# Both later LayerNorms of a two-layer decoder step rearranged, with the last one's statistics taken on four token quarters

## The chip, the cores and the metric

The kernel runs on one core of a Trainium2 chip. The metric is the device time of one launch in microseconds (us), the median of the runs shown. The engines are TensorE (PE), VectorE (DVE), ScalarE (ACT), GpSimd (POOL) and SyncE (SP), which issues all transfers.

## The reference

Two layers run over 512 prompt tokens and 64 sample tokens (8 sequences of 8), with 1024 channels. Layer 0 mixes by a gated depthwise convolution, layer 1 by gated dilated attention in three groups with caches. Each layer ends in

```
x <- LayerNorm(ALPHA * x + mixer(x)),  ALPHA = (2 * DEPTH) ** 0.25, DEPTH = 2
mu = mean(x); var = mean((x - mu) ** 2); y = (x - mu) * rsqrt(var + 1e-5) * g + b
```

The mean and variance are over the 1024 channels of one token. The outputs are y of prompt and sample, the new keys and values, the caches moved on by eight rows, and the convolution's state. All values are fp32.

## The kernel before, in words

Channels lie on the 128 partitions in 8 chunks (KC), tokens along the free dimension: first the 64 sample tokens (NS), then the 512 prompt tokens, 576 in all (NT). Each fp32 product is made of three faster ones of a high and a low part: act_hi with w_hi, act_lo with w_hi, act_hi with w_lo. A unit is 128 output channels with its weights of 128x1024. SyncE loads a unit to `landing`; ScalarE writes w_hi, and VectorE (up to the first units of layer 1) or GpSimd (afterwards, line 1341) writes w_lo. `tok(x)` is the 576 columns of PSUM pair x; SPLIT, 320 columns, is where a 576-column product is divided between two banks (lines 590 and 591).

The order on each engine is written out by hand, with counting semaphores between the engines. Sums over channels are products with a matrix of ones, and they leave the same sum on every partition.

The **first norm** of the change ends layer 0. Eight output units (N_OUT0 + m) leave a product in PSUM; `residual(m)` adds ALPHA times act_hi and act_lo in two VectorE operations (lines 1543 and 1546), `shift_chunk` adds a per-token shift taken from chunk 0 (line 1551), ScalarE squares (line 1180), and `add_chunk` and `add_square` add up chunks and squares on VectorE. TensorE sums over the partitions (lines 698 and 699). Then follow the mean out of PSUM (line 1196), the mean's square (1609), the variance (1613), the root (1198), the reciprocal (1617), and for each chunk k: `take_mean` (1602), `out_scale` (1606), ScalarE's affine operation twice (1201 for act_hi, 1203 for the full value), and the low part (1400), which signals y_split. TensorE takes the first four units of layer 1 together, chunk by chunk, as y_split comes.

Layer 1 is four groups of heads. After the last, a **tail** runs: eight output units of 24 products of 512 columns each, in two halves (`prompt_half`, line 986), between the sample's last key and value tiles (`tiles`, lines 749 and 803) and the sample's output products (`sample_unit`, line 998). A ring of five slots holds the tiles. `own_heads(hg, bh)` (line 1685) takes the sample's result out of PSUM and has to be done before the next set of value tiles writes there. `prompt_residual(m)` (lines 1830 and 1833) and the running sum x_all (line 1839) follow each unit.

The **last norm** starts when x_all holds all eight chunks: TensorE sums it (line 1028), ScalarE takes the mean out (1311), VectorE centres eight chunks (1872), ScalarE squares each (1316), TensorE sums each square (1034), then come root (1318), reciprocal (1883), eight scalings (1895), eight affine operations (1329), and a store for each chunk (558). The sample's own norm, of 64 tokens, goes through its steps in between (lines 1875 to 1898, 1321 to 1333), and its store comes last (560).

## Time and profile before

| | us |
|---|---|
| median of 3 runs | 1165.04 (1163.79 to 1168.33) |
| the profiled execution | 1174.37 |
| its span | 1172.5 |
| TensorE busy in the span | 1103.2 (94%) |
| VectorE, ScalarE, GpSimd busy | 529.3, 410.6, 224.5 |

The span is from the first to the last event of the profiled execution. Busy shares are averages over stages that differ; the two norms are short stretches of them. A row of a timeline has the start, the length, the engine, the line, the operation and its operands, and in brackets how long the engine had been idle and what ended that.

### The profile page before, as it was taken

To read this page: it belongs to the slowest core of one execution; us is meant where nothing else is said; L and a number is where in the kernel's file an instruction comes from. 1 tells how busy PE (TensorE), PEld (TensorE's weight loads), DVE (VectorE), ACT (ScalarE), POOL (GpSimd) and SP (SyncE) were. 2 spreads that over 40 slices of the span, in tenths; PEclk is the share of its full clock that TensorE was granted. 3 is DMA by queue.
4 is the path that set the end of the run, shared out by engine and by line. 5 is a ranking of instruction groups with operands and counts; after the bars stand their busy time and mean duration, and the time that the engine had idled before them with its cause. 6 is when DMAs were issued, how large, how long until landed. Compare 5 with 4: busy or idle time off the path is not lost.

```text
span 1172.5 us, 26171 instructions
## 1 busy us (share of the span) xinstructions
PE 1103.2 (94%) x11314; PEld 979.2 (84%) x11314; DVE 529.3 (45%) x1455; ACT 410.6 (35%) x832; POOL 224.5 (19%) x109
## 2 busy tenths in 40 slices
PE   7999999996999999999999999999999999998994
PEld 7778888996999988898888989888898888876572
DVE  5897898899022043324015233310703511465336
ACT  5646475435332341323213223322422422341005
POOL 1100100002232321321221222222222212231100
PEclk9999999998999999999999999999999999999897
DMA  8988889980699999989889999899998988969883
GB/s 300 298 262 287 277 277 369 376 334 19 232 381 407 371 386 353 374 331 362 323 327 420 346 373 359 315 356 357 363 388 327 382 303 336 391 224 352 321 306 118
DMA packets 72818, 380.57 MB, mean 325 GB/s; under 512 B 12160, under 2 KB 16128, under 8 KB 70016
## 3 DMA queue, kind: packets, MB, share of 16 engines
q1 hardware_dynamic: 72704, 378.90, 87.7%
q8 instruction: 89, 1.46, 0.5%
q14 instruction: 25, 0.20, 0.1%
HBM read 352.66 MB, written 192.21 MB: 465 GB/s over the span
## 4 chain that ended last, share of the span: by engine, by line
PE 84%; DMA 10%; DVE 3%; ACT 2%; issue 1%; ACTq 0%; DVEq 0%
PE pairA L580 11%; PE pairB L580 10%; PE pairA L581 9%; PE pairB L581 8%; PE pairA L590 5%; PE pairB L590 5%; DMA ring<-k_tiles 5%; DMA ring<-v_tiles 5%; PE pairA L591 4%; PE pairB L591 4%; PE pairC L803 3%; PE pairB L986 3%; PE pairC L625 3%; PE pairC L749 2%; PE pairC L832 1%
## 5 line engine op out<-in xcount | busy, mean ns | idle before, releaser
L1341 POOL TENSOR_TENSOR w_lo<-landing,w_hi 128x1024 fp32r<-128x1024 f32 x84 | 201.5, 2399 | 749.6 <-ACT w_hi L1049 609.6
L1049 ACT ACTIVATE w_hi<-landing 128x1024 fp32r<-128x1024 f32 x82 | 86.6, 1056 | 424.3 <-PE pairB L581 204.4
L1723 DVE COPY v_nat<-pairA 128x512 f32<-128x512 f32 x12 | 8.3, 691 | 245.8 <-PE pairA L872 245.8
L580 PE MATMUL pairA<-act_hi,w_hi 128*128 128x320 f32 x304 | 99.3, 327 | 0.0
L580 PE MATMUL pairB<-act_hi,w_hi 128*128 128x320 f32 x304 | 98.4, 324 | 0.0
L580 PE MATMUL pairA<-act_hi,w_lo 128*128 128x320 f32 x304 | 95.6, 314 | 0.0
L580 PE MATMUL pairA<-act_lo,w_hi 128*128 128x320 f32 x304 | 95.6, 314 | 0.0
L580 PE MATMUL pairB<-act_lo,w_hi 128*128 128x320 f32 x304 | 95.2, 313 | 0.0
L580 PE MATMUL pairB<-act_hi,w_lo 128*128 128x320 f32 x304 | 95.0, 313 | 0.0
L581 PE MATMUL pairB<-act_hi,w_lo 128*128 128x256 f32 x304 | 85.8, 282 | 1.9 <-issue 1.9
L581 PE MATMUL pairA<-act_lo,w_hi 128*128 128x256 f32 x304 | 86.2, 283 | 0.0
L581 PE MATMUL pairA<-act_hi,w_hi 128*128 128x256 f32 x304 | 86.2, 283 | 0.0
L581 PE MATMUL pairA<-act_hi,w_lo 128*128 128x256 f32 x304 | 86.1, 283 | 0.0
L581 PE MATMUL pairB<-act_hi,w_hi 128*128 128x256 f32 x304 | 85.8, 282 | 0.0
L581 PE MATMUL pairB<-act_lo,w_hi 128*128 128x256 f32 x304 | 85.7, 282 | 0.0
L1077 ACT ACTIVATE prod<-u_in,vec_sb 128x64 f32<-128x64 f32 x248 | 62.2, 404 | 25.1 <-DVE res L1435 23.7
L580 PEld LDWEIGHTS pairA<-act_hi,w_hi 128*128 128x128 f32 x304 | 57.9, 191 | 9.0 <-issue 7.6
L580 PEld LDWEIGHTS pairB<-act_hi,w_hi 128*128 128x128 f32 x304 | 57.3, 189 | 6.5 <-issue 6.5
L581 PEld LDWEIGHTS pairB<-act_hi,w_lo 128*128 128x128 f32 x304 | 58.5, 192 | 2.1 <-issue 2.1
L803 PE MATMUL pairC<-ring,p_col 128*32 128x256 f32 x832 | 55.0, 389 | 4.9 <-DMA ring<-v_tiles 4.8
L581 PEld LDWEIGHTS pairA<-act_hi,w_hi 128*128 128x128 f32 x304 | 59.1, 194 | 0.0
L581 PEld LDWEIGHTS pairA<-act_hi,w_lo 128*128 128x128 f32 x304 | 59.0, 194 | 0.0
(450 smaller groups left out, 2792.6 us busy)
## 6 DMA issues: line engine op xcount, KB each, us to landing
kept<-cache SPq DMA_DIRECT2D x64, 2040.0 KB, 15.9
landing<-w_units SPq DMA_DIRECT2D x120, 512.0 KB, 10.6
ring<-k_tiles SPq DMA_DIRECT2D x104, 512.0 KB, 7.7
ring<-v_tiles SPq DMA_DIRECT2D x104, 512.0 KB, 6.4
kept<-cache SPq DMA_DIRECT2D x16, 2016.0 KB, 13.5
u_rep<-u_in SPq DMA_DIRECT2D x32, 262.0 KB, 4.8
kept<-cache SPq DMA_DIRECT2D x8, 960.0 KB, 13.9
kv_new<-kT SPq DMA_DIRECT2D x24, 288.0 KB, 8.8
```

The source lines that it names most:

```text
L580: pe.matmul(tok(s, 0, SPLIT), lhs, x[:, k, 0:SPLIT], start=first, stop=last)
L581: mm = pe.matmul(tok(s, SPLIT, NT), lhs, x[:, k, SPLIT:NT], start=first, stop=last)
L590: pe.matmul(tok(out, 0, SPLIT), lhs, x[:, k, 0:SPLIT], start=first, stop=last)
L591: return pe.matmul(tok(out, SPLIT, NT), lhs, x[:, k, SPLIT:NT], start=first, stop=last)
L625: mm = pe.matmul(C[g * IB:(g + 1) * IB, 512:512 + SEQ], bands[:, j % 2, g, m, :], u_rep[:, g, SH * m:SH * m + SEQ], start=m == 0, stop=m = ...
L749: mm = pe.matmul(S[32 * b:32 * b + 32, cols], q_row[:, t, ch, b, :, :].rearrange("p h q -> p (h q)"), keys(ch, b), start=first and ch == 0 ...
L803: mm = pe.matmul(C[32 * b:32 * b + 32, at:at + 2 * P], p_col[:, t, 32 * b:32 * b + 32], ring[:, (hg * TILES_HG + tt) % RING, b * 2 * P:(b ...
L832: mm = pe.transpose(T[:, at:at + P], probs[:, u % HELD, at:at + P], ident[:, :])
L986: mm = pe.matmul(unit_bank(m), w[:, s, k * P:(k + 1) * P], x, start=k == 0 and q == 0, stop=k == KC - 1 and q == 2)
L1049: act.activation(w_hi[:, m % 2, :], landing[:, m % LAND, :], ACT.Copy).then_inc(hi_done, 1)
L1077: act.activation(prod[:, :, w], u_in[:, j, US + w * NB:US + w * NB + NS], ACT.Copy, scale=vec[:, j, w:w + 1]).then_inc(prod_done, 1)
L1341: return pool.tensor_tensor(dst, src, hi.bitcast(F32), ALU.subtract)
```

## The change

First norm:
- For chunks 6 and 7 the residual is begun ahead of the product: `late_base` makes ALPHA times act_hi and act_lo plus the shift, and `late_residual` adds the product.
- ScalarE squares the mean out of PSUM straight to `rstd`; its table for the root is loaded ahead of the last square. TensorE's sum of the square of chunk 6 moves ahead of the sum of chunk 7.
- For chunk 0, variance, root, reciprocal, scale, affine operation and low part go in two token pieces, of 320 and of 256 columns. The full affine value comes from VectorE, to `sq`. TensorE multiplies the two pieces one after the other.

Last norm:
- For m = 1 to 7 ScalarE writes ALPHA times act_hi (`base_high`), VectorE adds ALPHA times act_lo (`prompt_base`) and a shift taken from chunk 0 (`shift_base`), so `prompt_residual(m)` is one addition of the product. Squares are of the shifted values, added up by VectorE (`add_ln_square`) during the tail; the variance is the mean square less the squared mean.
- The second half of unit 7 comes after all products of the sample, and is itself cut in two, with the sums of the sample's norm between and behind.
- `quarter_sums` places the sums of four token quarters of 128 on four strips of 32 partitions. Variance, root and reciprocal work on 128 columns, and four products with a broadcast column of the identity spread the result to bank A, from which `ln_scale` reads it.
- VectorE takes the mean off chunks 0 to 3, GpSimd off chunks 4 to 7. The sample's affine operations all go to ScalarE, ahead of the prompt's, and its store goes first.

```diff
+    sp.wait_ge(sample_out, SAMPLE_STEPS)
+    sp.dma_start(o["yT"][:, :, 0:NS], ys[:, :, :]).then_inc(y_stored, 16)
     for k in range(KC):
         sp.wait_ge(ln_act, k + 1)
...
     out_sum_of(3, sg[:, 1, :], True, False)
+    pe.wait_ge(out_sq, KC - 1)
+    out_sum_of(3, sq[:, (KC - 2) % 2, :], False, False)
     pe.wait_ge(out_cent, KC)
     out_sum_of(2, res[:, KC - 1, :], False, True).then_inc(out_sum, 1)
-    for k in (KC - 2, KC - 1):
-        pe.wait_ge(out_sq, k + 1)
-        mm = out_sum_of(3, sq[:, k % 2, :], False, k == KC - 1)
-    mm.then_inc(out_sqsum, 1)
+    pe.wait_ge(out_sq, KC)
+    out_sum_of(3, sq[:, (KC - 1) % 2, :], False, True).then_inc(out_sqsum, 1)
 
 
     for m in range(4):
         pe.wait_ge(w_split, LAND + N_IN1 + m + 1)
-    pe.wait_ge(out_part, KC)
+    pe.wait_ge(out_cent, KC)
     pe.wait_ge(out_var, 2)
-    for ks in (*((k,) for k in range(KC - 2)), (KC - 2, KC - 1)):
-        pe.wait_ge(y_split, ks[-1] + 1)
+    pe.wait_ge(out_mean, 1)
+    for lo_, hi_ in ((0, SPLIT), (SPLIT, NT)):
+        pe.wait_ge(y_split, 1 if lo_ == 0 else 2)
+        for m in range(4):
+            for q in range(3):
+                w = (hi_of(N_IN1 + m), hi_of(N_IN1 + m), lo_of(N_IN1 + m))[q]
+                x = (act_hi, act_lo, act_hi)[q]
+                pe.matmul(tok(m, lo_, hi_), w[:, 0:P], x[:, 0, lo_:hi_], start=q == 0, stop=False)
+    for ks in (*((k,) for k in range(1, KC - 2)), (KC - 2, KC - 1)):
+        pe.wait_ge(y_split, ks[-1] + 2)
...
+    def quarter_sums(bank, x, first, last):
+
+        for t in range(NCL):
+            mm = pe.matmul(bank[t * IB:(t + 1) * IB, 0:P], ones[:, 0:IB], x[:, t * P:(t + 1) * P],
+                           start=first, stop=last)
+        return mm
...
+        for half in range(2 if m < KC - 1 else 1):
...
+            if (m, half) == (1, 0):
+                pe.wait_ge(res_done, 1)
+                pe.matmul(DD[:, 512:512 + SEQ], ones[:, :], xs[:, 0, :], start=True, stop=True)\
+                    .then_inc(x_shift_sum, 1)
...
-    for m in range(LAND + 1):
-        sample_unit(m, (KC - 2, KC - 1))
-    pe.wait_ge(x_added, KC - 1)
-    pe.matmul(DD[:, 512:512 + SEQ], ones[:, :], x_all[:, :], start=True, stop=True).then_inc(ln_sum, 1)
-    for m in range(LAND + 1, KC):
+    for m in range(KC):
         mm = sample_unit(m, (KC - 2, KC - 1))
-    mm.then_inc(proj_done, 1)
-    for k in range(KC):
-        pe.wait_ge(ln_sq, k + 1)
-        pe.matmul(A[:, 0:SEQ], ones[:, :], sq1[:, k % 2, :], start=k == 0, stop=k == KC - 1).then_inc(ln_sqsum, 1)
+    mm.then_inc(sample_part, 1)
+    pe.wait_ge(x_shift_ready, 1)
+    pe.wait_ge(x_added, KC - 2)
+    pe.matmul(DD[:, 512:512 + SEQ], ones[:, :], x_all[:, :], start=True, stop=False)
+    quarter_sums(C, x_all[:, :], True, False)
+    pe.wait_ge(ln_sq_added, KC - 2)
+    quarter_sums(A, std1[:, :], True, False)
+    prompt_half(KC - 1, 1, (4, 5))
     pe.wait_ge(sample_out, 4)
-    pe.matmul(A[:, 512:512 + NS], ones[:, :], y_norm[:, 0, :], start=True, stop=True).then_inc(ln_sum, 1)
+    pe.matmul(A[:, 512:512 + NS], ones[:, :], y_norm[:, 0, :], start=True, stop=True).then_inc(y_sum, 1)
+    prompt_half(KC - 1, 1, (6, 7))
     pe.wait_ge(sample_out, 8)
-    pe.matmul(A[:, 512 + NS:512 + 2 * NS], ones[:, :], y_norm[:, 2, :], start=True, stop=True).then_inc(ln_sqsum, 1)
+    pe.matmul(A[:, 512 + NS:512 + 2 * NS], ones[:, :], y_norm[:, 2, :], start=True, stop=True).then_inc(y_sqsum, 1)
+    pe.wait_ge(res_part, KC)
+    quarter_sums(C, xs[:, KC - 1, :], False, True).then_inc(ln_quarter_sum, 1)
+    pe.matmul(DD[:, 512:512 + SEQ], ones[:, :], xs[:, KC - 1, :], start=False, stop=True).then_inc(ln_sum, 1)
+    pe.wait_ge(ln_sq, KC)
+    quarter_sums(A, sq1[:, (KC - 1) % 2, :], False, True).then_inc(ln_sqsum, 1)
+    pe.wait_ge(ln_rstd, 1)
+    for t in range(NCL):
+        mm = pe.matmul(A[:, t * P:(t + 1) * P], ident[:, t * IB:t * IB + 1].to_broadcast([P, P]), rstd1[:, 0:P],
+                       start=t == 0, stop=True, skip_group_check=True)
+    mm.then_inc(ln_spread, 1)
...
+    load_table(ACT.Sqrt)
     out_square(7)
-    load_table(ACT.Sqrt)
     act.wait_ge(out_sum, 1)
+    act.activation(rstd[:, :], tok(2), ACT.Square, scale=1.0 / D).then_inc(out_mean_sq, 1)
     act.activation(neg_mean[:, :], tok(2), ACT.Copy, scale=-1.0 / D).then_inc(out_mean, 1)
-    act.wait_ge(out_var, 2)
-    act.activation(std[:, :], std[:, :], ACT.Sqrt, bias=vec[:, 0, V_EPS:V_EPS + 1]).then_inc(out_std, 1)
-    for k in range(KC):
-        act.wait_ge(out_scaled, k + 1)
+    for i, (lo_, hi_) in enumerate(((0, SPLIT), (SPLIT, NT))):
+        act.wait_ge(out_var, i + 1)
+        act.activation(std[:, lo_:hi_], std[:, lo_:hi_], ACT.Sqrt, bias=vec[:, 0, V_EPS:V_EPS + 1]).then_inc(out_std, 1)
+    for i, (lo_, hi_) in enumerate(((0, SPLIT), (SPLIT, NT))):
+        act.wait_ge(out_scaled, i + 1)
+        act.activation(act_hi[:, 0, lo_:hi_], res[:, 0, lo_:hi_], ACT.Identity, bias=vec[:, 0, V_B0:V_B0 + 1],
+                       scale=vec[:, 0, V_G0:V_G0 + 1]).then_inc(y_hi, 1)
...
+    def base_high(m):
+        act.activation(xs[:, m, :], act_hi[:, m, NS:NT].bitcast(F32), ACT.Copy, scale=ALPHA).then_inc(base_hi, 1)
...
+    act.wait_ge(res_part, 1)
+    base_high(1)
     exp_rows(HG - 1, 0)
+    act.wait_ge(x_shift_sum, 1)
+    act.activation(rstd1[:, :], DD[:, 512:512 + SEQ], ACT.Copy, scale=-1.0 / P).then_inc(x_shift_ready, 1)
+    for m in range(2, KC):
+        base_high(m)
     split_hi(N_OUT1, 0, 0, 3)
+    ln_square(0)
+    ln_square(1)
     split_hi(N_OUT1, 0, 0, 4)
     exp_rows(HG - 1, 1)
+    ln_square(2)
     for m in range(5, KC):
         split_hi(N_OUT1, 0, 0, m)
-    act.wait_ge(ln_sum, 1)
-    act.activation(neg_mean1[:, :], DD[:, 512:512 + SEQ], ACT.Copy, scale=-1.0 / D).then_inc(ln_mean, 1)
-    for k in range(KC):
-        act.wait_ge(ln_cent, k + 1)
-        if k >= 2:
-            act.wait_ge(ln_sqsum, k - 1)
-        act.activation(sq1[:, k % 2, :], xs[:, k, :], ACT.Square).then_inc(ln_sq, 1)
-    act.wait_ge(ln_sqsum, KC)
-    act.activation(std1[:, :], A[:, 0:SEQ], ACT.Sqrt, scale=1.0 / D, bias=vec[:, 0, V_EPS:V_EPS + 1])\
-        .then_inc(ln_std, 1)
-    act.wait_ge(ln_sum, 2)
+        ln_square(m - 2)
+    ln_square(6)
+    act.activation(warm[:, :], vec[:, 0, V_EPS:V_EPS + 1], ACT.Sqrt)
...
+    ln_square(7)
+    act.wait_ge(ln_quarter_sum, 1)
+    act.activation(x_all[:, 0:P], C[:, 0:P], ACT.Square, scale=1.0 / D).then_inc(ln_mean_sq, 1)
+    act.wait_ge(ln_sum, 1)
+    act.activation(neg_mean1[:, :], DD[:, 512:512 + SEQ], ACT.Copy, scale=-1.0 / D).then_inc(ln_mean, 1)
+    act.wait_ge(ln_var, 1)
+    act.activation(std1[:, 0:P], std1[:, 0:P], ACT.Sqrt, bias=vec[:, 0, V_EPS:V_EPS + 1]).then_inc(ln_std, 1)
+    act.wait_ge(sample_out, 11)
+    for k in range(KC):
+        act.activation(ys[:, k, :], ys[:, k, :], ACT.Identity, bias=vec[:, k, V_B1:V_B1 + 1],
+                       scale=vec[:, k, V_G1:V_G1 + 1]).then_inc(sample_out, 1)
     for k in range(KC):
         act.wait_ge(ln_scaled, k + 1)
         act.activation(xs[:, k, :], xs[:, k, :], ACT.Identity, bias=vec[:, k, V_B1:V_B1 + 1],
                        scale=vec[:, k, V_G1:V_G1 + 1]).then_inc(ln_act, 1)
...
+    pool.wait_ge(ln_mean, 1)
+    for k in range(4, KC):
+        pool.tensor_tensor(xs[:, k, :], xs[:, k, :], neg_mean1[:, :], ALU.add).then_inc(ln_cent_pool, 1)
...
+    def late_base(m):
+
+        dve.wait_ge(mid_split, KC)
+        dve.scalar_tensor_tensor(out=res[:, m, :], in0=act_hi[:, m, :].bitcast(F32), scalar=ALPHA,
+                                 in1=shift[:, :], op0=ALU.mult, op1=ALU.add).then_inc(late_part, 1)
+        dve.wait_ge(late_part, 2 * (m - LATE) + 1)
+        dve.scalar_tensor_tensor(out=res[:, m, :], in0=act_lo[:, m, :].bitcast(F32), scalar=ALPHA, in1=res[:, m, :],
+                                 op0=ALU.mult, op1=ALU.add).then_inc(late_part, 1)
+
+    def late_residual(m):
+        dve.wait_ge(late_part, 2 * (m - LATE) + 2)
+        dve.wait_ge(proj_done, N_OUT0 + m + 1)
+        dve.tensor_tensor(res[:, m, :], res[:, m, :], tok(m % 2), ALU.add).then_inc(out_cent, 1)
...
     shift_chunk(5)
     add_chunk(5)
+    late_base(6)
     add_square(4)
-    residual(6)
-    shift_chunk(6)
+    late_residual(6)
+    late_base(7)
     add_chunk(6)
     add_square(5)
-    residual(7)
-    shift_chunk(7)
+    late_residual(7)
...
+    def first_var(lo_, hi_):
+        dve.scalar_tensor_tensor(out=std[:, lo_:hi_], in0=tok(3, lo_, hi_), scalar=1.0 / D, in1=rstd[:, lo_:hi_],
+                                 op0=ALU.mult, op1=ALU.subtract).then_inc(out_var, 1)
+
+    def first_mean(lo_, hi_):
+        dve.tensor_tensor(res[:, 0, lo_:hi_], res[:, 0, lo_:hi_], neg_mean[:, lo_:hi_], ALU.add).then_inc(off_mean, 1)
+
+    def first_scale(lo_, hi_):
+        i = 1 if lo_ == 0 else 2
+        dve.wait_ge(out_std, i)
+        dve.reciprocal(rstd[:, lo_:hi_], std[:, lo_:hi_]).then_inc(out_rstd, 1)
+        dve.wait_ge(out_rstd, i)
+        dve.wait_ge(off_mean, i)
+        dve.tensor_tensor(res[:, 0, lo_:hi_], res[:, 0, lo_:hi_], rstd[:, lo_:hi_], ALU.mult).then_inc(out_scaled, 1)
+        dve.wait_ge(out_scaled, i)
+        dve.tensor_scalar(sq[:, 0, lo_:hi_], res[:, 0, lo_:hi_], vec[:, 0, V_G0:V_G0 + 1], vec[:, 0, V_B0:V_B0 + 1],
+                          ALU.mult, ALU.add).then_inc(first_ready, 1)
+
+    def first_low(lo_, hi_):
+        i = 1 if lo_ == 0 else 2
+        dve.wait_ge(y_hi, i)
+        dve.wait_ge(first_ready, i)
+        lo(act_lo[:, 0, lo_:hi_], sq[:, 0, lo_:hi_], act_hi[:, 0, lo_:hi_]).then_inc(y_split, 1)
...
+    dve.wait_ge(out_mean_sq, 1)
+    dve.wait_ge(out_sqsum, 1)
+    first_var(0, SPLIT)
+    first_var(SPLIT, NT)
     dve.wait_ge(out_mean, 1)
+    first_mean(0, SPLIT)
+    first_scale(0, SPLIT)
+    first_mean(SPLIT, NT)
+    first_low(0, SPLIT)
+    first_scale(SPLIT, NT)
     take_mean(1)
+    first_low(SPLIT, NT)
+    out_scale(1)
+    for k in range(1, KC):
         if k + 1 < KC:
+            take_mean(k + 1)
             out_scale(k + 1)
+        dve.wait_ge(y_hi, k + 2)
+        dve.wait_ge(y_ready, k)
...
+    def prompt_base(m):
+
+        dve.wait_ge(base_hi, m)
+        dve.scalar_tensor_tensor(out=xs[:, m, :], in0=act_lo[:, m, NS:NT].bitcast(F32), scalar=ALPHA,
+                                 in1=xs[:, m, :], op0=ALU.mult, op1=ALU.add).then_inc(base_done, 1)
...
+    def shift_base(m):
+        dve.wait_ge(base_done, m)
+        dve.tensor_tensor(xs[:, m, :], xs[:, m, :], rstd1[:, :], ALU.add).then_inc(base_shifted, 1)
...
+        dve.tensor_tensor(xs[:, m, :], xs[:, m, :], unit_bank(m), ALU.add).then_inc(res_part, 1)
...
     p_fill(hg, 1, A, 0)
     p_fill(hg, 1, A, 1)
     p_fill(hg, 1, A, 2)
+    for m in (4, 5):
+        prompt_base(m)
+        shift_base(m)
+    add_ln_square(3)
     own_heads(hg, 0)
...
     dve.wait_ge(sample_out, 7)
     dve.tensor_reduce(y_norm[:, 2, :], ys_sq.rearrange("p k n -> p n k"), mybir.AxisListType.X, ALU.add)\
         .then_inc(sample_out, 1)
+    prompt_residual(KC - 1)
+    dve.wait_ge(sample_out, 9)
+    dve.reciprocal(y_norm[:, 4, :], y_norm[:, 3, :]).then_inc(sample_out, 1)
+    dve.wait_ge(sample_out, 10)
+    dve.tensor_tensor(ys[:, :, :], ys[:, :, :], over(y_norm[:, 4, :]), ALU.mult).then_inc(sample_out, 1)
+
+    def ln_center(k):
+        dve.tensor_tensor(xs[:, k, :], xs[:, k, :], neg_mean1[:, :], ALU.add).then_inc(ln_cent, 1)
+
+    def ln_scale(k):
+        if k < 4:
+            dve.wait_ge(ln_cent, k + 1)
+        else:
+            dve.wait_ge(ln_cent_pool, k - 3)
+        dve.tensor_tensor(xs[:, k, :], xs[:, k, :], A[:, 0:SEQ], ALU.mult).then_inc(ln_scaled, 1)
+
+    dve.wait_ge(ln_mean_sq, 1)
+    dve.wait_ge(ln_sqsum, 1)
+    dve.scalar_tensor_tensor(out=std1[:, 0:P], in0=A[:, 0:P], scalar=1.0 / D, in1=x_all[:, 0:P],
+                             op0=ALU.mult, op1=ALU.subtract).then_inc(ln_var, 1)
+    dve.wait_ge(ln_mean, 1)
+    ln_center(0)
+    dve.wait_ge(ln_std, 1)
+    dve.reciprocal(rstd1[:, 0:P], std1[:, 0:P]).then_inc(ln_rstd, 1)
+    ln_center(1)
+    ln_center(2)
+    dve.wait_ge(ln_spread, 1)
     for k in range(KC):
+        ln_scale(k)
+        if k + 3 < 4:
+            ln_center(k + 3)
```

## Rows read from the trace of the kernel before

**Rows 1.** The head of the page.
```profile
span 1172.5 us, 26171 instructions
```

**Rows 2.** The chain of waits, 262 to 283: start, length, what.
```profile
270.39 3.77 DVE rstd L1617
...
277.62 0.61 PE pairA L590
...
278.44 0.27 PE pairA L590
```

**Rows 3.** Timeline of VectorE before the first norm.
```profile
242.62 0.76 DVE L1543 SCALAR_TENSOR_TENSOR res<-act_hi,pairA 128x576 f32<-128x576 f32 x1 [0.60 <-PE pairA L591]
...
257.81 0.75 DVE L1564 TENSOR_TENSOR sg<-sg,sq 128x576 f32<-128x576 f32 x1
```

**Rows 4.** Timeline of TensorE, 264 to 306.
```profile
264.71 0.81 PE L698 MATMUL pairC<-res,ones 128*128 128x320 f32 x2 [0.49 <-DVE res L1551]
...
282.76 0.31 PE L590 MATMUL pairA<-act_hi,w_hi_more 128*128 128x320 f32 x1
...
305.05 0.28 PE L591 MATMUL pairD<-act_hi,w_lo_more 128*128 128x256 f32 x1
```

**Rows 5.** Windows: length, busy PE, PEld, DVE, ACT, POOL, clock, DMA share, GB/s.
```profile
281.00:282.00 1.00, 1.00 (x7) 1.00 (x6) 1.00 (x2) 1.00 (x2) 0.00 (x0) 0.59 0.00 0
1113.24:1118.00 4.76, 4.76 (x13) 3.54 (x12) 0.00 (x0) 0.00 (x0) 0.00 (x0) 0.50 0.06 22
```

**Rows 6.** Timeline of SyncE, 225 to 420.
```profile
302.96 0.34 SPq L526 DMA_DIRECT2D kv_new<-kT  x1
```

**Rows 7.** The chain of waits, 1105 to 1172.
```profile
1113.24 5.11 PE pairB L986 x12
...
1135.52 5.55 PE pairB L986 x24
1141.07 3.52 PE pairD L998 x32
1144.59 0.93 PE pairD L1028 x2
...
1168.02 1.32 ACT ys L1333 x4
```

**Rows 8.** Waits of TensorE, 1045 to 1145: total, times, longest.
```profile
PE pairC L749 <- DMA ring<-k_tiles: 3.2, 5, 0.7
PE pairC L803 <- DMA ring<-v_tiles: 2.9, 3, 1.5
```

**Rows 9.** VectorE's groups by form, 1040 to 1173: busy, mean ns.
```profile
L1883 DVE RECIPROCAL rstd<-std 128x512 f32<-128x512 f32 x1 | 3.3, 3346 | 0.0
...
L1891 DVE RECIPROCAL y_norm<-y_norm 128x64 f32<-128x64 f32 x1 | 0.6, 553 | 0.0
```

**Rows 10.** Timelines of VectorE and TensorE in the tail.
```profile
1102.41 0.41 DVE L1685 TENSOR_TENSOR s_probs<-pairC,head_mask_sb 128x256 f32<-128x256 f32 x1
...
1105.74 0.64 PE L803 MATMUL pairC<-ring,p_col 128*32 128x256 f32 x8 [1.11 <-DMA ring<-v_tiles]
```

**Rows 11.** Timeline of ScalarE at the end.
```profile
1162.03 5.99 ACT L1329 ACTIVATE xs<-xs,vec_sb 128x512 f32<-128x512 f32 x8
```

**Rows 12.** Timelines of GpSimd and VectorE, 365 to 1080.
```profile
365.84 2.36 POOL L1341 TENSOR_TENSOR w_lo<-landing,w_hi 128x1024 fp32r<-128x1024 f32 x1 [11.53 <-ACT w_hi L1049]
...
367.94 0.69 DVE L1716 TENSOR_TENSOR res<-pairD,zT 128x512 f32<-128x512 f32 x1 [2.59 <-PE pairD L849]
...
1036.99 2.80 POOL L1341 TENSOR_TENSOR res_low<-res,mid_hi 128x512 fp32r<-128x512 f32 x2 [4.99 <-ACT mid_hi L1292]
...
1077.06 2.44 POOL L1341 TENSOR_TENSOR w_lo<-landing,w_hi 128x1024 fp32r<-128x1024 f32 x1 [11.44 <-ACT w_hi L1049]
...
1077.32 2.73 DVE L1839 TENSOR_TENSOR x_all<-x_all,xs 128x512 f32<-128x512 f32 x1
```

**Rows 13.** Transfers of the output y: time from issue to landing.
```profile
DMA to landing us min/median/max: 2.0/2.0/2.7
```

139 lines of the change are left out of this document (79 added, 60 removed).

## The prediction

> **What bounds the kernel now.** I read four views in this order. First the span, 1172.5 us [rows 1]. Then the chain of waits around each of the two norms, because there TensorE stands still: for the first from the last output product to the first product of the next layer, for the last to the end of the span. Then the timelines of VectorE and TensorE in those stretches, to see what is in order behind what. Last, VectorE beside GpSimd, since the change gives GpSimd work there.
>
> In the first norm the last output product ends at 262.1 and the next layer's first product begins at 277.62; a 576-column reciprocal of 3.77 us lies in the middle [rows 2]. VectorE is already late before it: it never rests from 242.6 on, and add_square(4) at 257.81 stands ahead of everything that belongs to chunks 6 and 7 [rows 3]. After the norm TensorE never rests either: chunk 1 of the four first units begins at 282.76, and from there 7 chunks of about 3.2 us each follow to 305.4 [rows 4]. That first chunk cost 5.14 us, since the clock was granted at 0.50 (1.2 GHz) until 281.8 [rows 5]. No transfer is issued there, and the queue is restarted by the store of the second unit's keys at 302.96, which waits for those products [rows 6]. So whatever TensorE gains in this norm moves the transfers as well, and the rest of the kernel follows.
>
> At the end, the last product (m = 7) ends at about 1141.2, the sample's remainder and the column sum at 1145.5, and ScalarE's last operation at 1169.3 [rows 7]. In the tail up to 1145 TensorE waits for DMA alone, 3.2 and 2.9 us [rows 8]: DVE and ScalarE have room, and what is moved ahead there is mostly hidden.
>
> **First norm, step by step.** The two residual operations of chunks 6 and 7 move ahead of the product's end, and the shift addition disappears into them. Counted, though, each chunk still has three operations, and VectorE is saturated. From add_square(4)'s old place at 257.81 I lay the new list end to end at the old pitches (0.67 us, 0.79 where one operation needs the one before): two for late_base(6), add_square(4), late_residual(6), two for late_base(7), add_chunk(6), add_square(5), late_residual(7) gives 6.4 us and an end at 264.2, against 264.66 before. The 1.5 us that seem saved are only 0.45. TensorE's five sums of 0.97 us start 0.7 later (the added chunk sum is later by as much) but run without the 0.49 us gap of before [rows 4]: out_sum at 266.9, out_sqsum at 267.9, as now. The square root's table is loaded at 262.5, in a pause of ScalarE.
>
> From there, in us: the squared mean by ScalarE ready at 267.6; variance of 320 columns 267.95 to 268.4; its root to 268.95; the reciprocal of 320 columns. The trace has 0.55 for 64 columns and 3.35 for 512 [rows 9], so 6.25 ns a column: 320 cost 2.15 and 256 cost 1.75. It ends at 271.2, the scale at 271.7, ScalarE's high half at 272.3, the low half at 272.85, and TensorE starts at 273.0, 4.6 us earlier than now. But the second part needs its own reciprocal, after the first's low half in VectorE's order: 272.8 to 274.55, scale, affine copy and take_mean(1) to 275.85, low half at 276.2, and chunk 1 (scale, two ScalarE operations, low half) at 279.3. Twelve 320-column products at the low clock are 3.2 us (0.27 each [rows 2]), twelve of 256 columns 2.6: done by 278.9. TensorE then waits for chunk 1 and begins it at 279.45 instead of 282.76. **Gain 3.3 us**, not 4.6. Chunks 2 to 7 keep VectorE's old pace (chunk 5 ready at 292, the last two at 295.4, each within 0.3 us of when TensorE now asks). If VectorE slips there, each us slipped is lost; if the clock returns no earlier than 281.8, chunk 1 costs 1.2 us more. Bounds 2.0 and 3.6.
>
> **Tail before 1135.** TensorE gets one more 512-column sum (0.93 [rows 7]) after the half (1, 0). It lies ahead of transfers for which TensorE waits 1.3 us in that unit (part of the 3.2 [rows 8]): free; without that cover, 0.93. ScalarE's six base_high (0.6 each) delay the split of unit 3 from 1062.1 to 1064.5, and unit 3 is asked for only at 1081.5: free. VectorE gets base, shift and square additions. Most fall in pauses, one set doesn't: after p_fill, four base operations and add_ln_square(3), 3.3 us, stand before own_heads(0), which goes from 1102.41 to 1105.7 and ends at 1106.1. The value tile that waits for it starts at 1105.74 now [rows 10]. **Cost 0.35 us.** Were those operations blocked by GpSimd as well (below), 2.4 us more.
>
> **The end.** Old times, plus that 0.35 at the close. Half (7, 0) ends at 1138.3; the sample's unit 7 and all eight remainders (1.38 and 3.52) bring TensorE to 1143.2. Sum of x_all 0.93; the quarter sums are 128 columns on four separate column strips, like the tiles of which eight rounds take 1.7 us, so 0.22 each: 1144.6. Products of k = 4, 5 to 1146.0, of 6, 7 to 1147.6. Meanwhile the sample chain: sum 1146.3, mean 1146.6, centre 1147.3, square 1147.95, reduction 1148.9. VectorE takes residual(7) only behind that reduction, so it starts 1.2 us after its product is ready: 1149.5. Then the quarter sum, the full sum to 1150.85, the mean out to 1151.5 (ln_mean); quarter variance and root in its shadow, 1151.8. This replaces eight centrings, eight squares with sums, table load and a 512-column root: ln_std at 1151.8 instead of 1156.1.
>
> Next, without GpSimd in the way: centre 0 to 1152.2, a 128-column reciprocal 0.95 (instead of 3.35) to 1153.2, the four spreading products. Nothing in the trace has this form; 64-column fp32 products take 0.23 each and four would be 0.9, at half clock 1.9: I take 1.1, because TensorE worked until 1151. It ends at 1154.35 behind centres 1 and 2. Then ScalarE's eight of 0.75 (5.99 for all [rows 11]) from the second scale on would end at 1161.7.
>
> But GpSimd's four means start at ln_mean too. Two 512-column operations took 2.80 us [rows 12]: 1.40 each. And VectorE's additions with both operands in SBUF stand still while GpSimd works: x_all at 1077.32 took 2.73 us and ended 0.55 after GpSimd did, where one with a PSUM operand inside a GpSimd operation took its plain 0.69 [rows 12]. All of ln_center is of the first kind; ln_scale reads its factor from PSUM bank A and is of the second. Alternating: centre 0 to 1152.2, GpSimd to 1153.6, centre 1 to 1154.25, GpSimd to 1155.6, centre 2 to 1156.25, scale 0 to 1156.9, centre 3 (behind GpSimd's third, 1157.6) to 1158.2, and seven scales from 1158.2. ScalarE's second operation begins at 1158.95 and the last ends at 1164.3; the sample's eight are done long before. With the 0.35, 1164.65, against 1169.34 now. The last transfer is now 2 KB a partition row, landing 2.0 us after issue at the median, and the sample's, at 2.7, is no longer last [rows 13]; with 0.4 to the end of the span, it closes at 1167.1. **Gain 5.4 us.** Bounds: 8.0 (no blocking), 4.3 (GpSimd first at ln_mean, so that centre 0 and the reciprocal wait too).
> The Trainium skill, SBUF — State Buffer, section "SBUF: two separate sides", says the pair of ports shared by VectorE and GpSimd is an exclusive lock: whoever starts first holds it for the instruction. By that the offload of four means speaks against itself, and the trace agrees, with the 2.73 against 0.69 above. By a rule of shared bandwidth instead, the sum would lie between 5.4 and 8.0.
>
> **Sum.** 3.3 + 5.4 = 8.7 us. The profiled execution took 1174.37 us with 1172.5 in its span; it should go to 1165.7. It is 9.3 over the median of 1165.04, so the difference is applied to that: 1165.04 - 8.7 = 1156.3.
>
> **Rivals.**
> 1. No blocking at the end (8.0 instead of 5.4): 1153.7. For it: a GpSimd operation may be put where VectorE reads PSUM. Against: [rows 12].
> 2. The low clock moves. From 1107.9 to 1118 the clock was at 0.50 [rows 5], after TensorE had waited for a tile: one half of a unit took 5.11 us [rows 7], where two together take 5.55 elsewhere, so 2.3 lost; the sample part and tiles of the 5.3 us before it ran at half speed too, about 2.6 more, 4.9 in all. With so_own and the tiles shifted, it can vanish (1151.4) or come a second time (1161.2). The profile has several such stretches, the position of which depends on what TensorE did shortly before.
> 3. The first norm's gain goes: VectorE late at chunks 5 to 7, held by GpSimd's weight splits, so that TensorE waits 2 us there: 1158.5; with all 3.3 gone, 1159.6.
> 4. Slower: VectorE late in the tail. The change puts some 27 two-SBUF-operand additions there instead of 15, and six GpSimd splits of 2.4 us may each hold one. If each of the last six units then waits 2.0 us for its row sums or a free bank, that is 12 us and the end is 3.3 slower: 1168.3. It decides from 8.7 us of waits for VectorE; now there are none, and VectorE is idle for 32 us before its residuals.
> 5. It does nothing measurable: the first norm gives nothing and the end is held by ScalarE anyway; 1162.
>
> **Chances.** Forecast 0.52, rival 1 0.10, rival 2 0.10 down and 0.07 up, rival 3 0.13, rival 5 0.05, rival 4 0.03. The range is from 1151.4 to 1160.0. About 0.5% (5.8 us) is what a measurement of this kernel can tell: faster than 1159.2 are the forecast, rivals 1 and 2 down and most of 3, 0.84; within 0.5% 0.13; slower 0.03.
>
> **What would show it.** First product of the next layer at 273, chunk 1 at 279.5, key store at 299.7. A wait of about 0.35 us for s_probs in the tail. Last residual right behind the sample's second reduction. Centrings of 2 us beside GpSimd's 1.4. ScalarE's last operation 4.5 us earlier, and no sample store at the end. Wrong if spreading costs over 2 us, if chunk 0 begins after 275, or if TensorE waits for VectorE between 1055 and 1135.

## The result, and the profile after

The changed kernel took 1160.98 us (median of 20 runs, 1151.61 to 1167.85); the kernel before, run beside it, 1165.83 us (20 runs, 1161.36 to 1170.94). The ratio is 0.9961, 95% interval 0.9944 to 0.9979: faster by 2.4 to 6.5 us, 4.85 between the medians. The prediction was 1156.3, a gain of 8.7, with a range up to 1160.0. The sign was right, the size was not. The changed kernel's profiled execution took 1158.23 us.

Both kernels differ from run to run by more than the change is worth, so one profile against one profile misleads. The profiled execution of before was 8.5 us over the median of its runs, that of after 2.8 under: the spans differ by 16.4 us, the medians by 4.85.

```profile
span 1156.1 us, 26280 instructions
```

I therefore read stretches, from one event to another, rather than times of day. For the first norm they are counted from VectorE's shift addition of chunk 4, which in before is the first of these rows; the second is its last low half:

```profile
254.21 0.75 DVE L1551 TENSOR_TENSOR res<-res,shift 128x576 f32<-128x576 f32 x1
...
294.53 0.76 DVE L1400 TENSOR_TENSOR act_lo<-res,act_hi 128x576 fp32r<-128x576 f32 x1 [0.76 <-ACT res L1203]
```

In the changed kernel that shift addition is at 255.15. First VectorE there (timeline; start, length, line, operation, idle time before and what ended it):

```profile
255.15 0.75 DVE L1644 TENSOR_TENSOR res<-res,shift 128x576 f32<-128x576 f32 x1
...
263.00 0.75 DVE L1651 TENSOR_TENSOR sg<-sg,res 128x576 f32<-128x576 f32 x1
...
270.24 2.14 DVE L1711 RECIPROCAL rstd<-std 128x320 f32<-128x320 f32 x1
...
274.04 1.75 DVE L1711 RECIPROCAL rstd<-std 128x256 f32<-128x256 f32 x1
...
285.07 3.00 DVE L1695 TENSOR_TENSOR res<-res,neg_mean 128x576 f32<-128x576 f32 x1
...
292.37 2.85 DVE L1699 TENSOR_TENSOR res<-res,rstd 128x576 f32<-128x576 f32 x1
...
296.98 0.76 DVE L1479 TENSOR_TENSOR act_lo<-res,act_hi 128x576 fp32r<-128x576 f32 x1 [1.10 <-ACT res L1257]
```

and TensorE in the same stretch:

```profile
263.90 0.78 PE L716 MATMUL pairC<-sg,ones 128*128 128x320 f32 x2 [0.84 <-DVE sg L1651]
...
268.39 0.59 PE L717 MATMUL pairD<-sq,ones 128*128 128x256 f32 x2
274.27 0.60 PE L754 MATMUL pairA<-act_hi,w_hi_more 128*128 128x320 f32 x1 [5.28 <-DVE act_lo L1479]
...
280.95 0.41 PE L608 MATMUL pairA<-act_hi,w_hi_more 128*128 128x320 f32 x1 [0.94 <-DVE act_lo L1479]
...
297.79 0.41 PE L608 MATMUL pairA<-act_hi,w_hi_more 128*128 128x320 f32 x1 [0.57 <-DVE act_lo L1479]
...
304.19 0.28 PE L609 MATMUL pairD<-act_hi,w_lo_more 128*128 128x256 f32 x1
```

The first product comes 19.12 us behind the shift, against 23.41 before [rows 2, 4]: 4.3 earlier. Chunk 1 begins at 25.80 against 28.55: 2.75 earlier. The last of the first products ends at 49.32 against 51.12: only 1.8 earlier. TensorE now waits twice for VectorE (0.94 us at chunk 1, 0.57 at chunks 6 and 7), and VectorE's last low half ends 42.6 behind the shift where it had ended 41.1 behind it.

In the tail, TensorE waits 1.51 us for own_heads, where in before it waited 1.11 us for the tile [rows 10], so 0.4 more (VectorE, then TensorE):

```profile
1098.61 0.42 DVE L1802 TENSOR_TENSOR s_probs<-pairC,head_mask_sb 128x256 f32<-128x256 f32 x1
```
```profile
1099.08 0.64 PE L829 MATMUL pairC<-ring,p_col 128*32 128x256 f32 x8 [1.51 <-DVE s_probs L1802]
```

At the end, VectorE, GpSimd, TensorE and ScalarE of the changed kernel:

```profile
1137.63 0.68 DVE L1972 TENSOR_TENSOR xs<-xs,pairB 128x512 f32<-128x512 f32 x1
...
1141.31 1.59 DVE L2054 TENSOR_TENSOR xs<-xs,neg_mean 128x512 f32<-128x512 f32 x1
1142.82 0.94 DVE L2070 RECIPROCAL rstd<-std 128x128 f32<-128x128 f32 x1
1143.69 2.56 DVE L2054 TENSOR_TENSOR xs<-xs,neg_mean 128x512 f32<-128x512 f32 x2
...
1141.09 6.27 POOL L1465 TENSOR_TENSOR xs<-xs,neg_mean 128x512 f32<-128x512 f32 x4 [25.66 <-ACT neg_mean L1400]
...
1143.82 2.08 PE L1084 MATMUL pairA<-rstd,ident_sb 128*128 128x128 f32 x8 [2.85 <-DVE rstd L2070]
...
1148.55 5.04 ACT L1409 ACTIVATE xs<-xs,vec_sb 128x512 f32<-128x512 f32 x7 [0.86 <-DVE xs L2061]
```

The last stretch is counted from the second product of the half (7, 0) of the last unit to the end of the span: it was 36.91 us, and now it is 31.84. GpSimd's first mean began 0.22 us ahead of centre 0, which then took 1.59 instead of 0.68. In another profile of the same kernel (the run after_again below) VectorE was first, by 0.02 us:

```profile
1143.06 0.68 DVE L2054 TENSOR_TENSOR xs<-xs,neg_mean 128x512 f32<-128x512 f32 x1
1143.66 0.95 DVE L2070 RECIPROCAL rstd<-std 128x128 f32<-128x128 f32 x1
...
1143.08 6.82 POOL L1465 TENSOR_TENSOR xs<-xs,neg_mean 128x512 f32<-128x512 f32 x4 [25.11 <-ACT neg_mean L1400]
...
1144.66 1.16 PE L1084 MATMUL pairA<-rstd,ident_sb 128*128 128x128 f32 x8 [1.95 <-DVE rstd L2070]
```

There the stretch is 30.15. From the start of that reciprocal both profiles need 13.27 us to the end, though the spread took 2.08 us in one and 1.16 in the other: two centrings of 2.56 together cover it either way.

What makes the one or the other first is in TensorE's last column sums, for the mean (L1079) and for the squares (L1020). In the changed kernel's first profile, with the variance behind them:

```profile
1138.72 1.66 PE L1079 MATMUL pairD<-xs,ones 128*128 128x512 f32 x2
1140.31 0.66 PE L1020 MATMUL pairA<-sq,ones 128*32 128x128 f32 x8
1141.10 0.29 DVE L2065 SCALAR_TENSOR_TENSOR std<-pairA,x_all 128x128 f32<-128x128 f32 x1 [1.24 <-PE pairA L1020]
```

and in after_again:

```profile
1141.24 1.13 PE L1079 MATMUL pairD<-xs,ones 128*128 128x512 f32 x2
1142.29 0.43 PE L1020 MATMUL pairA<-sq,ones 128*32 128x128 f32 x8
1142.86 0.29 DVE L2065 SCALAR_TENSOR_TENSOR std<-pairA,x_all 128x128 f32<-128x128 f32 x1 [0.47 <-PE pairA L1020]
```

In the first the granted clock fell to 0.50 in the middle of these sums (0.59 over the us from 1139, 0.50 from 1140 on); in the second it was 1.00 through all of them. The variance needs both sums and the mean only one, and VectorE takes the variance ahead of centre 0, so slow sums let GpSimd start first.

### The profile page after: what moved, and what is told of

It reads as the page before. It is cut to its first block, busy times and chain, and to the rows that moved or that the text cites. A ratio compares the mean times of both kernels' runs of the same rounds, so it can differ in the third digit from the quotient of the medians.

```text
span 1156.1 us, 26280 instructions
## 1 busy us (share of the span) xinstructions
PE 1092.7 (95%) x11342; PEld 970.6 (84%) x11342; DVE 530.4 (46%) x1467; ACT 416.6 (36%) x848; POOL 230.9 (20%) x113
## 4 chain that ended last, share of the span: by engine, by line
PE 77%; DMA 12%; DVE 6%; issue 2%; ACT 2%; ACTq 0%; DVEq 0%
PE pairA L598 11%; PE pairB L598 11%; PE pairB L599 8%; PE pairA L599 8%; DMA ring<-k_tiles 6%; DMA ring<-v_tiles 4%; PE pairA L608 4%; PE pairB L608 4%; PE pairC L829 4%; PE pairA L609 3%; PE pairB L609 3%; PE pairB L1012 3%; PE pairC L643 3%; PE pairC L775 2%; PE pairC L858 1%
## 5 line engine op out<-in xcount | busy, mean ns | idle before, releaser
L1417 POOL TENSOR_TENSOR w_lo<-landing,w_hi 128x1024 fp32r<-128x1024 f32 x84 | 201.7, 2401 | 742.7 <-ACT w_hi L1097 598.3
L1097 ACT ACTIVATE w_hi<-landing 128x1024 fp32r<-128x1024 f32 x82 | 86.6, 1056 | 403.2 <-PE pairB L599 202.8
L599 PE MATMUL pairB<-act_hi,w_lo 128*128 128x256 f32 x304 | 85.5, 281 | 0.0
L598 PEld LDWEIGHTS pairA<-act_hi,w_hi 128*128 128x128 f32 x304 | 57.0, 188 | 8.7 <-issue 7.7
L599 PEld LDWEIGHTS pairB<-act_lo,w_hi 128*128 128x128 f32 x304 | 58.3, 192 | 0.0
## 6 DMA issues: line engine op xcount, KB each, us to landing
kept<-cache SPq DMA_DIRECT2D x64, 2040.0 KB, 16.4
```

Source lines behind the costliest of these rows:

```text
L598: pe.matmul(tok(s, 0, SPLIT), lhs, x[:, k, 0:SPLIT], start=first, stop=last)
L599: mm = pe.matmul(tok(s, SPLIT, NT), lhs, x[:, k, SPLIT:NT], start=first, stop=last)
L1097: act.activation(w_hi[:, m % 2, :], landing[:, m % LAND, :], ACT.Copy).then_inc(hi_done, 1)
L1417: return pool.tensor_tensor(dst, src, hi.bitcast(F32), ALU.subtract)
```

## The experiments

Four sets of four, each on one chip with the kernel before beside it; ratios are to that one. The kernel before had medians there of 1170.65 (35 runs), 1170.35 (29), 1171.34 (23) and 1171.07 (31). Two theories at the start. **A**: every step is worth what the prediction says, and the shortfall is draw and measurement. **B**: one of the steps gives less, the first norm above all (rival 3). I come back to both at the end.

The edits come with the sections below.

| run | median us | ratio (95%) |
|---|---|---|
| e1_first_norm | 1166.45 | 0.9962 (0.9932 to 0.9992) |
| e2_last_norm | 1163.42 | 0.9951 (0.9923 to 0.9978) |
| e3_means_on_vectore | 1164.34 | 0.9964 (0.9933 to 0.9996) |
| e4_own_heads_first | 1162.61 | 0.9929 (0.9899 to 0.9960) |
| e5_keep_te_busy | 1165.96 | 0.9945 (0.9918 to 0.9972) |
| e6_splits_after_norm | 1167.93 | 0.9963 (0.9933 to 0.9993) |
| after_again | 1162.24 | 0.9947 (0.9921 to 0.9973) |
| before_again | 1181.68, one run | |
| e7_three_more_reciprocals | 1180.91 | 1.0078 (1.0047 to 1.0109) |
| e8_heads_and_residual_first | 1162.72 | 0.9919 (0.9889 to 0.9949) |
| e9_and_late_splits | 1162.29 | 0.9939 (0.9912 to 0.9965) |
| e10_first_norm_once_more | 1167.76 | 0.9970 (0.9944 to 0.9995) |
| e11_means_after_reciprocal | 1166.88 | 0.9953 (0.9919 to 0.9988) |
| e12_three_orders_mended | 1161.19 | 0.9908 (0.9876 to 0.9940) |
| e13_changed_kernel_third_draw | 1165.80 | 0.9958 (0.9934 to 0.9982) |
| e14_last_norm_alone_second_draw | 1165.82 | 0.9947 (0.9919 to 0.9975) |

### One part alone

e1 is the kernel before with the first norm's edits, e2 with all the others. e10 and e14 are the same two once more. The edit of e1, at its core:

```diff
+            late_base(6)
...
-            residual(6)
-            shift_chunk(6)
+            late_residual(6)
+            late_base(7)
...
-            out_scale(0)
+            first_scale(0, SPLIT)
+            first_mean(SPLIT, NT)
+            first_low(0, SPLIT)
+            first_scale(SPLIT, NT)
```

> The kernel before with the first norm's part of the change alone; the last norm and the tail as before. Theory A (the stretches add up: what the timelines of the two norms show passes through to the end): about 1.9 us faster, the stretch from the last output product to the last product of the four first units of layer 1 41.1 us instead of 43.0. Rival B (what is gained there is taken back in the attention stage, where transfers are 95% busy): no change within 0.5 us, with longer waits of TensorE for the ring's tiles between 300 and 1040. The prediction on record said 3.3.

> The kernel before with the last norm's and the tail's part of the change alone. Theory A: about 4.5 us faster (5.0 at the end, less 0.5 in the tail). Rival B (the end's gain is there, but the tail's extra work on VectorE and ScalarE makes TensorE wait more than the profile of the changed kernel shows): under 3 us faster. If A holds for both parts, the two together are 6.4, at the upper edge of the measured interval of 2.4 to 6.5.

> The first norm's part of the change alone, once more, on another draw of runs: the first time it was 0.9962 of the kernel before (0.9932 to 0.9992). Theory A (the part is worth the 1.8 us that the traces show between the shift of chunk 4 and the end of the first products): ratio 0.9985, between 0.997 and 1.000. Theory B (worth the 3.3 us of the prediction): 0.9972. Theory C (worth 4 us and more, as the first draw had it): 0.9965 or below.

> The tail and last norm's part of the change alone, on another draw: 0.9951 (0.9923 to 0.9978) the first time. Theory A (the two parts add up, first norm about 2 us and last norm about 5): 0.9955, and some 1.5 to 3 us slower than the changed kernel beside it. Theory B (the first norm's part is worth nothing once the last norm's is in): equal to the changed kernel beside it within 0.5 us.

e10 repeats e1, and e14 repeats e2. The two draws of each, weighted by their intervals, give 0.9967 +- 0.0019 for the first norm (3.9 us, give or take 2.3) and 0.9949 +- 0.0020 for the rest (6.0, give or take 2.3). Both parts are gains by their intervals, and both intervals hold the predicted terms. Times alone don't size the first norm. The runs of e1 and e10 had 36 and 34 us of low clock on the mean, those of the kernel before beside them 42 (twice the share by which the mean granted clock stays under 1, times the run), and within the runs of one kernel the time goes with it at 0.46 us for each us. How much of that difference the change makes is not shown. The traces of e1 and e10 say more; they are the same code. e1, timeline and then a window (length, busy PE, PEld, DVE, ACT, POOL, granted clock, DMA share, GB/s):

```profile
263.34 1.25 PE L716 MATMUL pairC<-sg,ones 128*128 128x320 f32 x2 [1.89 <-DVE sg L1604]
...
275.40 0.60 PE L754 MATMUL pairA<-act_hi,w_hi_more 128*128 128x320 f32 x1 [5.28 <-DVE act_lo L1432]
...
264.00:267.00 3.00, 3.00 (x8) 2.14 (x7) 2.79 (x3) 0.91 (x3) 0.00 (x0) 0.51 0.11 19
```

e10, the same three rows:

```profile
263.41 0.78 PE L716 MATMUL pairC<-sg,ones 128*128 128x320 f32 x2 [2.16 <-DVE sg L1604]
...
273.78 0.61 PE L754 MATMUL pairA<-act_hi,w_hi_more 128*128 128x320 f32 x1 [5.28 <-DVE act_lo L1432]
...
264.00:267.00 3.00, 3.00 (x14) 2.35 (x13) 2.87 (x3) 0.98 (x3) 0.00 (x0) 1.00 0.14 23
```

In e1 the clock was granted at 0.51 (the 1.2 GHz level) for 3 us in the middle of the norm's sums, and the first product came 20.81 us behind the shift of chunk 4; in e10 it stayed at 1.00, and it came 19.12 behind. To the end of the first products it was 50.83 and 49.31. With the old form it is 51.12, 50.71, 51.76 and 50.83 in four profiles (before, before_again, e2, e14). So where the low clock falls on the sums, most of this norm's gain is gone: 0.2 us is left on the mean of three such profiles.

Over all profiles: in 13 with the new first norm TensorE waited 0.69 to 2.48 us for the chunk sum sg ahead of the sums, and in four (e1, e5, e9, e11) the clock then fell in the sums. In the five with the old form it waited so once (1.38 in e2), and the clock fell there in none. The four had waited 1.89 to 2.10 us, but three others (2.16, 2.39, 2.48) kept the clock: the wait is seen with it, and I have not shown that it is the whole cause.

### GpSimd in the two norms

e3 leaves all eight centrings to VectorE:

```diff
-            pool.wait_ge(ln_mean, 1)
-            for k in range(4, KC):
-                pool.tensor_tensor(xs[:, k, :], xs[:, k, :], neg_mean1[:, :], ALU.add).then_inc(ln_cent_pool, 1)
...
-                if k + 3 < 4:
+                if k + 3 < KC:
                     ln_center(k + 3)
```

> The changed kernel with all eight centrings of the last norm on VectorE and none on GpSimd; the centring of chunk k + 3 follows the scale of chunk k. Theory A (GpSimd's work there blocks VectorE's centrings, so the offload gives back what it takes): last operation of ScalarE within 0.7 us of the changed kernel's, no centring longer than 0.7 us. Rival B (the offload saves four operations of 0.61 us): 2.4 us slower.

The stretch to the end was 30.52 us, against 30.15 with GpSimd's help: handing over four centrings of 0.61 us each is worth 0.37 us, since the three centrings that VectorE makes beside them take 3.71 us together (2.56 and 1.15) instead of about 1.9. The two behind the reciprocal took 1.22 in e3, 2.56 in the changed kernel. Where GpSimd's mean comes first, centre 0 loses another 0.91 us, and the handing over costs 0.5 us instead of gaining 0.4.

e11 holds GpSimd until the reciprocal is done:

```diff
             pool.wait_ge(ln_mean, 1)
+            pool.wait_ge(ln_rstd, 1)
```

> The changed kernel in which GpSimd's four means wait for the last norm's reciprocal as well. In the traces so far the stretch from the last output unit to the end came in two lengths, 30.15 and 31.8 us; in the longer one VectorE's first centring took 1.59 us, started together with GpSimd's first mean, and in the shorter one 0.68. Theory A (the first mean holds that centring, and the reciprocal behind it): the centring takes 0.68 in whatever state, and the stretch is 30.15 where it was that, and 30.9 where it was 31.8. Theory B (the longer stretch comes from the clock alone, by the spread's products): it stays at 31.8 in a trace that has TensorE at the low clock there, or the later means hold up the last scalings and it is above 31. Time: within 0.9 us of the changed kernel.

```profile
1154.60 0.68 DVE L2055 TENSOR_TENSOR xs<-xs,neg_mean 128x512 f32<-128x512 f32 x1
1155.20 0.95 DVE L2071 RECIPROCAL rstd<-std 128x128 f32<-128x128 f32 x1
...
1156.29 6.11 POOL L1466 TENSOR_TENSOR xs<-xs,neg_mean 128x512 f32<-128x512 f32 x4 [28.40 <-DVE rstd L2071]
...
1156.20 2.08 PE L1084 MATMUL pairA<-rstd,ident_sb 128*128 128x128 f32 x8 [1.95 <-DVE rstd L2071]
```

The clock was low from within the column sums on, and the spread took 2.08; yet centre 0 took 0.68, the stretch was 30.38, and from the reciprocal's start to the end it was 13.01 instead of 13.27. Theory A holds. The difference between 30.15 and 31.84 is the hold of centre 0 (0.91 us) and, for the other 0.8, the column sums of the last unit at the low clock ahead of it.

e6 moves two of ScalarE's weight splits, and with them GpSimd's low halves, behind the first norm:

```diff
-                if k in (3, 5):
-                    hi0(N_IN1 + 4 + (k - 3) // 2)
+            hi0(N_IN1 + 4)
+            hi0(N_IN1 + 5)
```

> The changed kernel with ScalarE's high parts of the units 4 and 5 of layer 1, and so GpSimd's low parts of them, moved behind the whole first norm. Theory A (the two GpSimd operations of 2.4 us hold VectorE's mean and scale at 285 and 292, and so cost TensorE its waits at chunks 6 and 7): no VectorE operation over 1 us between 275 and 298, and the stretch from the last output product to the last first-unit product 0.6 to 1.4 us shorter. Rival B (the slack was there anyway): the same stretch, or a later start of unit 4.

From the first product on no VectorE operation of the norm took over 0.8 us but the second reciprocal, TensorE's wait for chunks 6 and 7 was gone, and the first products ended 48.45 us behind the shift, not 49.32. In time it was no gain: 1167.93, against 1162.24 of the changed kernel beside it. Its runs had more low clock, 44 us each on the mean against 35, which at 0.46 us each would be 4. Whether the edit brings that or the draw did, this run doesn't tell; e12, which has the edit too, had 36.

### The clock, and where runs differ

e5 gives TensorE three 512-column sums whose result nobody uses, one ahead of the sample's second sum and two ahead of the spread (the cut shows the two):

```diff
             quarter_sums(A, sq1[:, (KC - 1) % 2, :], False, True).then_inc(ln_sqsum, 1)
+            for _ in range(2):
+                pe.matmul(B[:, 0:SEQ], ones[:, :], sq1[:, 0, :], start=True, stop=True)
```

> The changed kernel with three 512-column sums of no use on TensorE in the last norm: one while it waits for the sample's second reduction, two while it waits for the quarter's reciprocal. Theory A (the four spreading products took 2.08 us because the clock was granted at 0.50 there, after TensorE had mostly waited): the spread takes 1.1 us, and the stretch from unit 7's first half to the end is 1 us shorter than the changed kernel's 31.8. Rival B (2.08 us is the form's own cost): unchanged, or longer by the added sums.

The spread took 1.16 us and the stretch 30.16, the same as without idle sums where centre 0 came first. There was nothing to gain from the spread's clock, and its median (1165.96, beside 1162.24) shows no gain. In this profile the clock fell only 22.3 us into the stretch; whether the first of the three sums always keeps it up through the column sums, one profile doesn't tell.

> The changed kernel itself, on this chip, for comparison with the others of this call and for a second profile. If the stretches add up, 6 us faster than before; if the low-clock stretches of the tail are what decides, its tail is again without one and it is more than 6 us faster.

> The kernel before itself, for a second profile: is there a low-clock stretch in the tail again (two of two profiles with the old tail had one near 1100, none of four with the new tail)?

The long stretch between the norms (end of the first products to the first half-unit of the last phase) is untouched, yet it was 739.0 and 744.6 us in the two profiles of before, 732.9, 737.3 and 742.7 in three of after, and 743.2 in e4. Two things account for it. TensorE's waits for key and value tiles were 6.8 to 13.2 us in 18 profiles, 10.9 on the mean with the old form of the first norm and 10.5 with the new: its gain is not given back there. What is left when all waits are taken out goes with the low clock: 711.4 us with none of it, 714.0 to 714.5 with 6.8 us (six profiles), about 714.4 and 715.4 with 10.2 (two), 716.3 to 718.0 with 13.7 (eight), 718.5 with 17.1. That is about 0.4 us lost for each us at the low level. In the last phase before unit 7 it costs more. e11 had 17 us there, between:

```profile
1092.00:1098.00 6.00, 6.00 (x27) 5.43 (x24) 1.16 (x6) 0.00 (x0) 0.00 (x0) 0.50 0.81 297
1109.00:1118.00 9.00, 9.00 (x41) 6.96 (x38) 4.54 (x9) 0.00 (x0) 0.00 (x0) 0.50 0.52 186
```

and needed 96.4 us for that phase where the twelve others of the new form needed 85.5 to 88.0. Of the five profiles with the old form of the tail three had low clock there (89.4 us with 6.8 us of it, 91.3 and 92.7 with 10.2; 85.6 and 86.5 without it), of the new one only e11. Whether the new tail makes the low clock rarer is not shown by so few.

### Does time at the first norm pass through?

e7 is the kernel before with its 576-column reciprocal four times instead of once:

```diff
             dve.reciprocal(rstd[:, :], std[:, :]).then_inc(out_rstd, 1)
-            dve.wait_ge(out_rstd, 1)
+            for again in range(3):
+                dve.wait_ge(out_rstd, again + 1)
+                dve.reciprocal(rstd[:, :], std[:, :]).then_inc(out_rstd, 1)
+            dve.wait_ge(out_rstd, 4)
```

> The kernel before with three more of its 576-column reciprocals in the first norm, each waiting for the one in front of it, between the standard deviation and the scaling. One such reciprocal took 3.75 us in the kernel before, so the first product after the norm starts about 11.3 us later. Theory A (time put in or taken out at the first norm passes to the end one for one): 11.3 us slower, ratio 1.0097. Theory B (the time at the first norm is partly taken up by waits behind it, which is also why the change's gain there came out small): clearly less than 11.3, such as 5 to 8 us, ratio 1.004 to 1.007; the stretch in which it is taken up should then show in the windows behind the first norm.

```profile
271.29 3.75 DVE L1617 RECIPROCAL rstd<-std 128x576 f32<-128x576 f32 x1 [0.18 <-ACT std L1198]
275.07 11.33 DVE L1620 RECIPROCAL rstd<-std 128x576 f32<-128x576 f32 x3
```

11.33 us put in, 9.1 measured, 5.5 to 12.8. In its profile the first products ended 11.6 us later behind the shift than in before, and the waits for key and value tiles behind them were 9.0 us, against 9.5 in before: nothing was taken up there. Theory A fits, but the interval of the times holds theory B's 5 to 8 us too.

### Orders of the tail, and all together

e4 takes own_heads ahead of the base operations:

```diff
+            own_heads(hg, 0)
             for m in (4, 5):
                 prompt_base(m)
                 shift_base(m)
             add_ln_square(3)
-            own_heads(hg, 0)
```

> The changed kernel with own_heads(hg, 0) ahead of the four base operations and the square addition that the change put before it. Theory A (TensorE's 1.5 us wait for s_probs covers the wait for a tile's transfer of about 1.1 us that was there before): 0.35 to 0.5 us faster, the wait now put down to a transfer. Rival B (the wait is lost time in full): 1.5 us faster.

Its ratio of 0.9929 is the lowest of its set, 1.7 us below the e3 beside it; the last phase took 86.07 us against 86.01 there. TensorE's wait for s_probs is gone in all four profiles with this order (e4, e8, e9, e12), and what it then waits there is for a tile, 0.5 us or less. The median says more than the traces bear out; e4's runs had 36 us of low clock, e3's 40, and I take the rest for a draw.

e8 adds to that the residual of block 7 ahead of the sample's second reduction. With it TensorE takes the quarter sum of block 7 ahead of the sample's second sum, ScalarE the square of block 7 ahead of the sample's root, and TensorE makes two unused sums ahead of the spread, as in e5. e9 is e8 with e6's edit. The cut shows VectorE's part.

```diff
+            prompt_residual(KC - 1)
             dve.wait_ge(sample_out, 7)
             dve.tensor_reduce(y_norm[:, 2, :], ys_sq.rearrange("p k n -> p n k"), mybir.AxisListType.X, ALU.add)\
                 .then_inc(sample_out, 1)
-            prompt_residual(KC - 1)
```

> The changed kernel with two orders mended: own_heads ahead of the base operations of blocks 4 and 5, and the residual of block 7 with its quarter sum and square ahead of the sample tokens' second reduction; TensorE also makes two idle 512-column sums before the spread. Theory A (the chain of the last norm starts at the residual of block 7, which waited about a microsecond behind the sample tokens' reduction): the stretch from the last output unit to the end of the span is 29.1 us, against 30.15 in the changed kernel at full clock, and the spread takes about 1.1 us for its eight products. Theory B (something else sets the start of the centring): the stretch stays at 30.1 or above. In the time: 1.0 us below the changed kernel, and another 0 to 0.4 from own_heads, so a ratio to the kernel before of 0.995, give or take 0.0025.

> The kernel of the run beside it (own_heads and residual first), and ScalarE's two weight splits of units 4 and 5 are issued behind the first norm's scaling loop rather than inside it, so that GpSimd's low halves of them come after it too and VectorE's scalings are not held by it. Theory A (GpSimd's splits hold VectorE in the norm, and the time is worth its full length): the stretch from the start of the shift of chunk 4 to the end of the first products is 0.9 us shorter than in the run beside it, and the time is 0.9 us less. Theory B (later splits make the next units late by as much): the stretch is shorter but the one behind it longer, and the times agree within 0.3 us.

The stretch was 31.08 us in e8 and 31.07 in e9, not 29.1: theory B. The residual did start 1.1 us earlier, but the variance came only 0.06 us earlier against the end of the products, and GpSimd got in ahead of centre 0. TensorE's full sum (L1079) still stood behind the sample's second sum (L1078), which now waited for the reduction that the residual had pushed back; the sample's scaling on VectorE took the rest. TensorE, then VectorE and GpSimd:

```profile
1143.69 0.43 PE L1020 MATMUL pairC<-xs,ones 128*32 128x128 f32 x8 [0.85 <-DVE xs L1974]
1144.65 0.43 PE L1078 MATMUL pairA<-y_norm,ones 128*128 128x64 f32 x2 [0.53 <-DVE y_norm L2048]
1144.92 1.08 PE L1079 MATMUL pairD<-xs,ones 128*128 128x512 f32 x2
```

```profile
1142.95 0.69 DVE L1974 TENSOR_TENSOR xs<-xs,pairB 128x512 f32<-128x512 f32 x1 [0.56 <-PE pairB L1012]
...
1146.87 1.66 DVE L2056 TENSOR_TENSOR xs<-xs,neg_mean 128x512 f32<-128x512 f32 x1
1148.45 0.94 DVE L2072 RECIPROCAL rstd<-std 128x128 f32<-128x128 f32 x1
...
1146.71 6.28 POOL L1467 TENSOR_TENSOR xs<-xs,neg_mean 128x512 f32<-128x512 f32 x4 [25.75 <-ACT neg_mean L1402]
```

e12 is the changed kernel with the edits of e4, e6 and e11, and e13 the changed kernel unaltered beside it.

> The changed kernel with own_heads first, the weight splits of units 4 and 5 behind the first norm's loop, and GpSimd's means behind the reciprocal. Theory A (what the trace shows of each adds up): 0.9 us from the splits, 0.4 to 0.9 from the means, 0 to 0.4 from own_heads, so 1.3 to 2.2 us below the changed kernel beside it, ratio to the kernel before 0.992 give or take 0.003. Theory B (later splits are paid back behind the norm, as the run with them alone hinted): within 1 us of the changed kernel. No VectorE operation over 1.2 us between the first norm's products; stretch from the shift of chunk 4 to the end of the first products 48.4 us.

> The changed kernel itself on another chip. Its ratio to the kernel before was 0.9961 (0.9944 to 0.9979) and 0.9947 (0.9921 to 0.9973). Theory A (the change is worth 5 to 6.5 us, 2 to 3.5 less than predicted): 0.9945 to 0.9957. Theory B (the prediction's 8.7 us was right and the first draw a poor one): 0.9925.

e12's first products ended 48.46 us behind the shift, and its last stretch was 29.90 us. It is the fastest of the set, 0.9908, against 0.9958 of the changed kernel; the medians differ by 4.6 us where the traces explain 1.3 to 2.2. Its runs had 36 us of low clock on the mean, e13's 43, which at 0.46 us each is 3 more. That it is faster than the kernel before is shown, its lead over the changed one only as a tendency.

## Why the prediction was wrong

Three draws of the changed kernel (0.9961, 0.9947, 0.9958), weighted by their intervals, give 0.9957 +- 0.0012: a gain of 5.0 us, give or take 1.4. The predicted 8.7 (0.9925) is outside. Theory A of the start is out, and B holds for one term.

**The first norm, gain 3.3: the mis-sized term.** It measured 1.8 us in seven profiles with the splits where they were (49.1 to 49.5 behind the shift, against 51.1) and 0.2 in the three of them in which the low clock fell on the sums (50.8 to 51.1): 1.3 on the mean. Step by step: the first product came 4.3 earlier, where 4.6 was said, and chunk 1 2.75 earlier, where 3.3 was said. Behind chunk 1 another 0.95 us of the gain went. The step that failed is "Chunks 2 to 7 keep VectorE's old pace ... the last two at 295.4, each within 0.3 us of when TensorE now asks". VectorE's last low half came 1.5 us later behind the shift than before, and TensorE waited 0.57 us for chunks 6 and 7. Part of the 1.5 is that chunk 1 was already 0.5 later on VectorE. Part is that the centring of a chunk now stands directly ahead of its scaling, which needs it, at a pitch of 0.78 us instead of 0.67: six times 0.11 is 0.7, an estimate from the rows. The hold by GpSimd's splits (3.00 and 2.85 us, as 2.66 and 2.95 before) was there before too, but then VectorE was 3.5 us ahead of what TensorE asked for at chunks 6 and 7; now that lead was gone, and the hold was no longer free. Without it, in e6, 0.87 of the 0.95 us came back. That is rival 3's mechanism at 0.9 of its 2 us; the other 0.55 of the shortfall stood at chunk 1. (The 2 us of rival 3 give 1158.3, not the 1158.5 written there.)

What stands before it held: the last sum ended 13.83 us behind the shift, against 13.68 in before, so "as now" to 0.15 us. But the prediction did not ask what TensorE does meanwhile. It waits 0.69 to 2.48 us for add_chunk(6), ahead of all the sums, and in four profiles the low clock came in them, 1.7 us each time. No term had that, and rival 2 priced the low clock in the tail alone.

**The tail, cost 0.35: not contradicted.** TensorE waited 1.51 for s_probs where it had waited 1.11 for the tile. Without low clock that phase took 85.6 and 86.5 us in the old form and 86.6 on the mean of twelve in the new (85.5 to 88.0), so 0.6 more within a scatter of that size. Rival 4 with its 12 us has no support: the 1.51 is TensorE's one wait of over 0.25 us for VectorE in that phase.

**The end, gain 5.4 with that 0.35, so 5.75 in its stretch: right, and by its mechanism.** Of the eight profiles with this order of the centrings (after, after_again, e2, e4, e5, e6, e13, e14), four had 30.15 or 30.16 us and four 31.3 to 32.1, against 36.91: gains of 6.8 and of 4.8 to 5.6, 5.95 on the mean. Centrings were held by GpSimd, scalings were not. GpSimd's means took 1.57 us each, not 1.40. Who is first at ln_mean was left open between "Alternating" and the bound "GpSimd first". VectorE is first by 0.01 to 0.02 us or GpSimd by 0.2, and in all eight it goes with the clock: where GpSimd was first the clock had fallen 14.6 to 15.6 us into this stretch, within the last column sums, and where VectorE was first it fell at 17.7 or later. The mean lands on the forecast partly by luck. "Alternating" was priced at 5.75 and gave 6.8, since the three held centrings cost 3.7 us where its times have 4.35, and every second profile or so has the other case. The spread's price had no bearing, for centres 1 and 2 cover 2.08 us as well as 1.16; so the prediction's sign of being wrong, a spread of over 2 us, came up and meant nothing.

The Trainium skill (SBUF — State Buffer, "SBUF: two separate sides") calls the pair of ports that VectorE and GpSimd share an exclusive lock, held by whichever starts first for its whole instruction. This case's traces agree: three centrings beside GpSimd's means took 3.71 us, and the three in e3, without them, about 1.9.

**The sum.** By the traces 1.3 + 5.95 - 0.4 = 6.9 us; timed, 5.0 +- 1.4. Of the 3.7 that are missing from 8.7, 2.0 are the first norm's, the end gave 0.2 more, and some 1.9 stay open: the traces' 6.9 lies 0.5 above the upper end of the timed interval, and no run says why. The two parts alone sum to 9.9 +- 3.2, and e14, without the first norm's part, was as fast as e13 beside it (1165.82 and 1165.80), which is theory B of e14. Their one profile each has e13's first products 1.7 us earlier and its last stretch 1.1 us longer, since GpSimd was first in it. So the times by themselves don't add up better than that.

**Rival 2, the low clock moves**: its price was about right (10.2 us of low clock in the tail made 91.3 and 92.7 us of 86.5, so 4.8 and 6.2, where 4.9 was said), and so was the remark that its place depends on what TensorE did. What the prediction didn't have is that the change could bring it to the first norm's sums. The range ended at 1160.0, hard by rival 3's 1159.6. It left out rival 2 upwards (1161.2), rival 5 (1162) and rival 4 (1168.3), 0.15 of the chances together, and left no room for how far the median of such runs is from one comparison to the next: the kernel before had 1165.83 in the first and 1170.35 to 1171.34 in the four others.

## What to carry to other kernels

When an engine is saturated, splitting its operations for an earlier start can give back later what it gains first: follow its list to the last chunk, with the real pitch of each dependent pair, and count the stretch from there. An offload to an engine that holds the first one's operations is worth what is left after the hold, here 0.37 us for four centrings, and less than nothing where it starts first; put its start behind the operation that the chain needs. Where one version varies by 15 us from run to run, compare stretches of traces, from the same event on, in several profiles of each form.

## What the runs showed of the hardware

- At the low level of the clock (0.50, 1.2 GHz) the loss was 0.4 us for each us in the long middle stretch, and 0.4 to 0.6 in the tail (2.9 us for 6.8, 4.8 and 6.2 for 10.2, 10.3 for 17). Over the runs of one kernel the time went with it at 0.46.
- A 128x512 addition on VectorE took 0.68 us where it began 0.01 to 0.02 us ahead of GpSimd's, and 1.59 to 1.66 where GpSimd's began 0.16 to 0.22 ahead.
- A 128-column reciprocal took 0.95 us, one of 320 columns 2.14 and one of 256 columns 1.75; the four spreading products (eight instructions) 1.16 us at full clock and 2.08 at half.
